# Rows of later expert items gathered by indirect transfer, expert weights loaded in slots of 2 MB

### What does this kernel compute?

```python
def moe_swiglu(xn, w_router, w_gate, w_up, w_down):     # xn: 256 tokens x 1024
    logits = jnp.einsum('nd,de->ne', xt, w_router, preferred_element_type=jnp.float32)
    top_vals, top_idx = lax.top_k(logits, TOP_K)        # 2 of 8 experts for each token
    gates = jax.nn.softmax(top_vals, axis=-1)
...
    def expert_block(args):
        xb, e = args
        hb = jax.nn.silu(xb @ w_gate[e]) * (xb @ w_up[e])   # 1024 -> 3584
        return hb @ w_down[e]                               # 3584 -> 1024
...
    out = jnp.zeros((N, D), jnp.float32).at[slot_tok].add(
        ys.astype(jnp.float32) * slot_gate[:, None])
```

### Which lines change?

The normalized tokens are written once to DRAM by GpSimd (`row_store`, 1 MB). For items 2 and later TensorE no longer gathers: it multiplies `sel` with the token numbers to get a column of row numbers (`number_rows`), VectorE copies it to `row_of` as integers, GpSimd fetches the rows with an indirect transfer into `xn`, and TensorE turns them with 8 transposes (`turn_rows`). Item 1 is gathered as before, with its columns placed 128 apart. The one-hots of the next full item are made a step earlier. The weights of the experts lie in DRAM so that two units are 16384 B in a row for each partition; one transfer of 2 MB loads both, with one semaphore, once both places are free. The last five dense units are loaded by three transfers in place of five.

```diff
--- before.py
+++ after.py
@@ -135,7 +136,7 @@
 def expert_units(a):
 
     gate, up, down = (a[f"moe_w_{n}"][0] for n in ("gate", "up", "down"))
-    out = np.empty((E, 2 * len(moe_plan()), P, UNIT), np.float32)
+    out = np.empty((E, len(moe_plan()), P, SLOT), np.float32)
     for e in range(E):
         for i, (kind, step, q) in enumerate(moe_plan()):
             w = min(CHUNK, (FE - 2 * CHUNK * step) // 2)
@@ -146,7 +147,7 @@
                     n = UNIT // (2 * w)
                     k = (2 * q + half) * n * P
                     block = columns((gate if kind == "g" else up)[e, k:k + n * P], step * 2 * CHUNK, 2 * w)
-                out[e, 2 * i + half] = block.reshape(P, UNIT)
+                out[e, i, :, half * UNIT:(half + 1) * UNIT] = block.reshape(P, UNIT)
     return out
 
 
@@ -257,8 +258,12 @@
         ctl_f = sb("ctl_f", [P, ITEMS + 1])
         ctl = sb("ctl", [P, ITEMS + 1], I32)
         cur = sb("cur", [P, 2 * TB])
+        token_id = sb("token_id", [P, TB])
+        row_of = sb("row_of", [P, 2], U32)
         selT = sb("selT", [P, TB, P], F32R)
         gate_s = sb("gate_s", [P, 1])
+
+        row_store = nc.dram_tensor("row_store", (SEQ, D), F32).ap()
         ps = ctx.enter_context(nc.psum_tensor("ps", [P, 8, BANK], F32))
 
 
@@ -359,6 +364,9 @@
         rw_h_ready, rw_l_ready, logitT_psum, logitT_ready, logits_ready, gap_ready, gap_exp, chosen, ranked, items_ready = map(sem, (
             "rw_h_ready", "rw_l_ready", "logitT_psum", "logitT_ready", "logits_ready", "gap_ready", "gap_exp", "chosen", "ranked", "items_ready"))
         cur_place_ready = sem("cur_place_ready")
+        rows_stored, rows_psum, rows_wanted, rows_asked = map(sem, (
+            "rows_stored", "rows_psum", "rows_wanted", "rows_asked"))
+        rows_in = [sem(f"rows_in{i}") for i in range(2)]
         cur_ready, sel_ready, selT_psum, selT_ready, gathered, gh_ready, gl_ready, y_hi_ready, y_ready, scattered = map(sem, (
             "cur_ready", "sel_ready", "selT_psum", "selT_ready", "gathered", "gh_ready", "gl_ready",
             "y_hi_ready", "y_ready", "scattered"))
@@ -385,30 +393,29 @@
 
             def load_item(pair, odd, e):
                 one = bass.ds(e, 1)
-                for i, (kind, step, q) in enumerate(MOE):
+                for i in range(G_ITEM):
                     s = moe_slot[i]
-                    for half in range(2):
-                        u = 2 * i + half
-                        if i >= SLOTS and odd:
-                            sp.wait_ge(unit_used, 2 * U_ITEM * pair + (U0 + U_ITEM + u - 2 * SLOTS + 1))
-                        elif i >= SLOTS:
-                            sp.wait_ge(lo_done, U_ITEM * pair + (U0 + u - 2 * SLOTS + 1))
-                        elif odd:
-
-                            sp.wait_ge(lo_done, U_ITEM * pair + (U0 + U_ITEM + u - 2 * SLOTS + 1))
-                        elif not isinstance(pair, int):
-
-                            sp.wait_ge(unit_used, 2 * U_ITEM * pair + (U0 + u - 2 * SLOTS + 1))
-                        elif owner[s]:
-                            if unit_of[owner[s]][-1] in whole_units:
-                                sp.wait_ge(unit_used, unit_of[owner[s]][-1] + 1)
-                            else:
-                                sp.wait_ge(lo_done, unit_of[owner[s]][-1] + 1)
-                            if s == SLOTS - 1:
-
-                                sp.wait_ge(zl_ready, 2)
-                                sp.wait_ge(unit_used, unit_of["ro0"][-1] + 1)
-                        load_unit(s, half, expert_w[one, u].rearrange("e p n -> p (e n)"))
+                    u = 2 * i + 1
+                    if i >= SLOTS and odd:
+                        sp.wait_ge(unit_used, 2 * U_ITEM * pair + (U0 + U_ITEM + u - 2 * SLOTS + 1))
+                    elif i >= SLOTS:
+                        sp.wait_ge(lo_done, U_ITEM * pair + (U0 + u - 2 * SLOTS + 1))
+                    elif odd:
+
+                        sp.wait_ge(lo_done, U_ITEM * pair + (U0 + U_ITEM + u - 2 * SLOTS + 1))
+                    elif not isinstance(pair, int):
+
+                        sp.wait_ge(unit_used, 2 * U_ITEM * pair + (U0 + u - 2 * SLOTS + 1))
+                    elif owner[s]:
+                        if unit_of[owner[s]][-1] in whole_units:
+                            sp.wait_ge(unit_used, unit_of[owner[s]][-1] + 1)
+                        else:
+                            sp.wait_ge(lo_done, unit_of[owner[s]][-1] + 1)
+                        if s == SLOTS - 1:
+
+                            sp.wait_ge(zl_ready, 2)
+                            sp.wait_ge(unit_used, unit_of["ro0"][-1] + 1)
+                    sp.dma_start(raw[:, s, :], expert_w[one, i].rearrange("e p n -> p (e n)")).then_inc(landed[s][0], 16)
 
             load_unit(0, 0, dense_w[0])
             for half in range(2):
@@ -430,10 +437,11 @@
                 load_item(pair, 0, sp.value_load(ctl[0:1, bass.ds(pair * 2, 1)], min_val=0, max_val=E - 1))
                 load_item(pair, 1, sp.value_load(ctl[0:1, bass.ds(pair * 2 + 1, 1)], min_val=0, max_val=E - 1))
 
-            for u in range(5):
-
-                sp.wait_ge(unit_used, 2 * U_ITEM * pairs + (U0 - U_ITEM + 2 * (G_ITEM - SLOTS) + u + 1))
-                load_unit(u // 2, u % 2, dense_w[U0 + u])
+            for s, n in enumerate((2, 2, 1)):
+
+                sp.wait_ge(unit_used, 2 * U_ITEM * pairs + (U0 - U_ITEM + 2 * (G_ITEM - SLOTS) + 2 * s + n))
+                sp.dma_start(raw[:, s, 0:n * UNIT].rearrange("p (u n) -> p u n", u=n),
+                             dense_w[U0 + 2 * s:U0 + 2 * s + n].rearrange("u p n -> p u n")).then_inc(landed[s][0], 16)
             for c in range(2):
                 h = slice(c * BANK, (c + 1) * BANK)
                 for t, ready in ((1, final_ready), (0, first_final_ready)):
@@ -474,6 +482,37 @@
             pool.wait_ge(res_added, 12)
             pool.memset(xp[:, :, 0:CONV - 1], 0.0).then_inc(xp_zero, 1)
 
+            pool.iota(token_id[:], [[P, TB]], base=0, channel_multiplier=1,
+                      allow_small_or_imprecise_dtypes=True).then_inc(consts, 1)
+            pool.wait_ge(first_xn_ready, 4)
+            for t in range(TB):
+                pool.dma_start(row_store[t * P:(t + 1) * P, :], xn[:, t, :]).then_inc(rows_stored, 16)
+            pool.wait_ge(rows_stored, 16 * TB)
+
+            pool.wait_ge(gathered, 4)
+
+            def rows_of_full(n):
+
+                pool.wait_ge(rows_wanted, n - 1)
+                pool.sem_inc(rows_asked, 1)
+                pool.indirect_dma_start(xn[:, 0, :], None, row_store,
+                                        bass.IndirectOffsetOnAxis(row_of[:, 0:1], 0)).then_inc(rows_in[0], 16)
+
+            def rows_of_half(n):
+
+                pool.wait_ge(rows_wanted, n - 1)
+                pool.sem_inc(rows_asked, 1)
+                pool.indirect_dma_start(xn[0:HALF, 1, :], None, row_store,
+                                        bass.IndirectOffsetOnAxis(row_of[0:HALF, 1:2], 0)).then_inc(rows_in[1], 16)
+
+            rows_of_full(2)
+            pool.wait_ge(items_ready, 2)
+            more = pool.value_load(ctl[0:1, ITEMS:ITEMS + 1], min_val=0, max_val=EXTRA // 2)
+            pairs = pool.snap(more + E // 2)
+            with pool.Fori(1, pairs) as pair:
+                rows_of_half(pair * 2 + 1)
+                rows_of_full(pair * 2 + 2)
+
 
         @block.tensor
         def _(pe):
@@ -864,14 +903,29 @@
             def gather(n, width=P):
 
                 pe.wait_ge(sel_ready, n + 1)
-                if isinstance(n, int) and n == 0:
+                if n == 0:
                     pe.wait_ge(first_xn_ready, 4)
                 for k in range(KD):
                     for t in range(TB):
-                        mm = pe.matmul(bank(6 + k // 4, (k % 4) * width, width), xn[:, t, k * P:(k + 1) * P],
+                        mm = pe.matmul(bank(6 + k // 4, (k % 4) * P, width), xn[:, t, k * P:(k + 1) * P],
                                        sel[:, t, 0:width], start=(t == 0), stop=(t == TB - 1))
                     if k % 4 == 3:
                         mm.then_inc(gathered, 1)
+
+            def number_rows(n):
+
+                pe.wait_ge(sel_ready, n + 1)
+                for t in range(TB):
+                    mm = pe.matmul(bank(7, 0, 1), sel[:, t, :], token_id[:, t:t + 1], start=(t == 0), stop=(t == TB - 1))
+                mm.then_inc(rows_psum, 1)
+
+            def turn_rows(landed_rows, which):
+
+                pe.wait_ge(rows_in[which], landed_rows)
+                for k in range(KD):
+                    tr = pe.transpose(bank(6 + k // 4, (k % 4) * P, P), xn[:, which, k * P:(k + 1) * P], ident[:])
+                    if k % 4 == 3:
+                        tr.then_inc(gathered, 1)
 
             moe_acc = [[4, 5]]
             dense_hid = TB * FSTEPS
@@ -929,13 +983,18 @@
                         down_full(p - 1)
                     if p == (1 if first else 0):
                         turn_sel(it)
```

(34 more changed lines are left out.)

### Where does the old version spend its time?

The page is one execution under the profiler, slowest core; times in us unless marked ns, Lnnn a source line. Parts: engine busy times, 40 slices in busy tenths (PEclk is TensorE's granted clock), DMA queues, the critical chain, the costliest instruction groups (busy, mean ns, idle before and its releaser), DMA issues.

```text
span 1357.6 us, 17147 instructions
## 1 busy us (share of the span) xinstructions
PE 1309.1 (96%) x6498; PEld 944.7 (70%) x6498; DVE 779.6 (57%) x780; ACT 683.2 (50%) x764; POOL 16.0 (1%) x23
## 2 busy tenths in 40 slices
PE   8998999999999899999999999999999989999996
PEld 7776788888897778863478873468883458884355
DVE  5565554445678688860188851178861058881026
ACT  6466644443869576730267740167750146761035
POOL 2200000000000000000000000000000000000000
PEclk9999999999999999999999999999999999999998
DMA  9611944343354589999999999999999999999980
GB/s 373 252 63 61 381 186 155 125 155 140 140 191 183 218 333 361 361 351 421 422 421 421 421 411 422 420 421 421 421 421 408 420 421 421 422 420 389 421 342 32
DMA packets 61137, 433.32 MB, mean 319 GB/s; under 512 B 7280, under 2 KB 7280, under 8 KB 8960
## 3 DMA queue, kind: packets, MB, share of 16 engines
q1 hardware_dynamic: 60320, 431.09, 78.3%
q10 hardware_dynamic: 576, 1.11, 0.2%
q0 software_dynamic: 160, 0.03, 0.0%
HBM read 431.15 MB, written 1.05 MB: 318 GB/s over the span
## 4 chain that ended last, share of the span: by engine, by line
PE 81%; DMA 6%; DVE 5%; ACT 4%; issue 3%; SPq 1%; POOL 0%; DVEq 0%; ACTq 0%
PE ps L526 19%; PE ps L516 18%; PE ps L518 18%; PE ps L965 13%; PE ps L977 4%; DMA raw<-in_expert_w 3%; DMA raw<-in_dense_w 3%; DVE w_lo L1598 2%; PE ps L871 1%; PE ps L889 1%; PE ps L935 1%; PE ps L828 1%; PE ps L607 1%; PE ps L667 1%; PE ps L609 1%
## 5 line engine op out<-in xcount | busy, mean ns | idle before, releaser
L1598 DVE TENSOR_TENSOR w_lo<-raw,w_hi 128x2048 fp32r<-128x2048 f32 x169 | 379.9, 2287 | 61.3 <-ACT w_hi L1066 50.2
L1066 ACT ACTIVATE w_hi<-raw 128x2048 fp32r<-128x2048 f32 x171 | 325.9, 1918 | 89.0 <-PE ps L526 80.2
L516 PE MATMUL ps<-w_hi,xh 128*128 128x512 f32 (+1 forms) x848 | 330.1, 391 | 9.8 <-DVE xl L1603 8.8
L518 PE MATMUL ps<-w_hi,xl 128*128 128x512 f32 (+1 forms) x848 | 326.7, 387 | 0.0
L526 PE MATMUL ps<-w_lo,xh 128*128 128x512 f32 (+1 forms) x848 | 220.1, 390 | 6.7 <-DVE w_lo L1598 5.8
L965 PE MATMUL ps<-raw,w_hi_p 128*64 128x512 f32 (+1 forms) x1024 | 196.8, 541 | 0.0
L1586 DVE TENSOR_TENSOR w_lo<-raw,w_hi 128x2048 fp32r<-128x2048 f32 (+1 forms) x66 | 150.3, 2279 | 72.7 <-PE ps L526 52.4
L516 PEld LDWEIGHTS ps<-w_hi,xh 128*128 128x128 f32 x848 | 160.1, 189 | 45.4 <-issue 13.9
L526 PEld LDWEIGHTS ps<-w_lo,xh 128*128 128x128 f32 x848 | 154.7, 188 | 47.3 <-DVE w_lo L1598 14.4
L518 PEld LDWEIGHTS ps<-w_hi,xl 128*128 128x128 f32 x848 | 160.0, 189 | 31.8 <-issue 0.2
L1054 ACT ACTIVATE w_hi<-raw 128x2048 fp32r<-128x2048 f32 (+1 forms) x66 | 124.6, 1894 | 75.2 <-PE ps L526 63.8
(11 more groups left out here) (304 smaller groups left out, 1017.7 us busy)
## 6 DMA issues: line engine op xcount, KB each, us to landing
raw<-in_expert_w SPq DMA_DIRECT2D x336, 1024.0 KB, 16.9
raw<-in_dense_w SPq DMA_DIRECT2D x71, 1024.0 KB, 8.2
raw<-in_x_turned SPq DMA_DIRECT2D x2, 512.0 KB, 7.3
res<-in_x SPq DMA_DIRECT2D x2, 512.0 KB, 11.3
raw<-in_dense_w SPq DMA_DIRECT2D x2, 512.0 KB, 4.0
out<-xn SPq DMA_DIRECT2D x4, 256.0 KB, 2.5
region<-in_p_turned ACTq DMA_DIRECT2D x2, 256.0 KB, 5.7
region<-in_ln_final ACTq DMA_DIRECT2D x1, 512.0 KB, 3.3
```

The source lines that it names most:

```text
L516: pe.matmul(b, a_hi[:, k, t * P:(t + 1) * P], hi(u, off, w), start=(first and k == 0), stop=False, skip_group_check=True)
L518: pe.matmul(b, a_lo[:, k, t * P:(t + 1) * P], hi(u, off, w), start=False, stop=False, skip_group_check=True)
L1066: act.activation(w_hi[:, (U0 + u) % HI_RING, :], raw[:, s, off:off + UNIT], ACT.Copy).then_inc(hi_done, 1)
L1598: dve.tensor_tensor(w_lo[:, (U0 + u) % LO_RING, :], raw[:, s, off:off + UNIT], w_hi[:, (U0 + u) % HI_RING, :].bitcast(F32), ALU.subtract). ...
```

### How long did it take before?

| | before |
|---|---|
| median of 3 runs | 1358.32 us (1357.62 to 1358.59) |
| the profiled execution | 1359.49 us, span 1357.6 us |
| TensorE matmul busy | 1309.1 us (96%) |
| VectorE busy | 779.6 us (57%) |
| ScalarE busy | 683.2 us (50%) |
| GpSimd busy | 16.0 us (1%) |
| loaded and stored by DMA | 433.32 MB |
| expert loads | 336 of 1024.0 KB, 16.9 us from issue to landing |

### What was expected?

The loads were taken to set the end, with TensorE some 2 us behind per pair. Fetches 6.8 us, packets and completions -9 and slower stretches -4 summed to -6 us: 1352 us, range 1344 to 1362 us.

### What happened to the run time?

Change in run time: +0.25%.

The kernel after takes 1361.63 us (median of 20 runs, 1359.85 to 1365.73), the kernel before, timed beside it, 1358.71 us. The ratio is 1.0025 with a 95% interval of 1.0017 to 1.0032: slower by 2.9 us.

The account below looks back on a forecast made before the run.

Parts of the forecast that it names:

- the 14 us that TensorE saves: Seven gathers on TensorE become transposes and a numbering, 2 us less each, counting only as far as the loads allow.
- the adverse case: Packets gain nothing, fetches cost 6.8 us, waiting for 2 MB adds 1 to 2 us a pair: 1364 us; slower 0.20.
- That the loads bind: Over 684 to 895 us DMA is 100% busy; loads set the end, TensorE some 2 us behind per pair.
- The price of the fetches: Seven indirect transfers fetch 2.9 MB, costing 6.8 us more load time at 421 GB/s.
- What the packets give: Over 270 units in the saturated stretch, 16 KB packets and halved completions save 5 to 13 us, 9 in the middle.
- Halved completions: In the loads, fewer small packets (2,701 of 24,324 before), counted with larger packets in the 9 us gain.
- The 4 us of slower stretches: Stretches where loads run below 421 GB/s hold about 4 us more, which deeper requests may close.
- some eight units of queue: The median load takes 19.6 us to land, so the load queue hardly runs dry despite slots freed by two units.

### Why was the prediction wrong?

The forecast was 1352 us, 6 us faster, from this sum: the fetched rows cost 6.8 us of load time, larger packets give back 9 us, the stretches where the loads had run below their rate give 4 us, and the 14 us that TensorE saves count only as far as the loads allow. The measured time is 1361.63 us, 2.9 us slower, ratio 1.0025 (1.0017 to 1.0032).

**The main cause.** Nothing in a slot of 2 MB can be used before all of it has landed, and this kernel turns from a half item, which uses weights faster than they arrive, to a full item, whose first unit ScalarE must split before TensorE can start. With units of 1 MB ScalarE waited at most 2.8 us there; with slots of 2 MB it waits 5.3 us, TensorE stands for 3.2 us, and its clock falls. With the first six slots of each full item landing in two halves, and all the rest of the change kept, the kernel took 1358.76 us against 1358.82 us before, ratio 0.9998 (0.9989 to 1.0008): that returns 3.0 us, the whole of the 2.9 us lost within the noise. The same edit also takes away the pause of the loads at the start of the half item (425 GB/s over 806 to 860 us, where it was 407), and no run separates the two. The lower clock is not needed for a loss of this size: slots of 2 MB with the old gathers lost 3.0 us with the granted clock at 1.00. In the sum of the forecast this wait stood at nothing; it was named only in the adverse case. It explains the loss and not the missing gain: of the 6 us forecast none came even with the turn mended, and the points below say where the terms went.

**That the loads bind: right, but not the whole of it.** With the indirect gather alone in units of 1 MB, and its fetches left out, the kernel took 1358.96 us against 1357.95 us (ratio 1.0003, 0.9994 to 1.0012), though TensorE was busy 3.9 us less in the 211 us from 684 us. (In the whole change TensorE is busy 11.6 us less over 585 to 1316 us, where 14 us were forecast.) So saved TensorE work is worth nothing while the loads bind. But faster loads in slots of 2 MB with the old gathers did not help either: that kernel took 3.0 us more than before. TensorE had 3.1 us of idle time in 211 us before the change and the loads 2 us, so each side stood right behind the other. The forecast noted that (TensorE some 2 us behind the loads per pair) and then added the gain of the loads as if only that side counted.

**The price of the fetches: right in kind, small in size.** 6.8 us were forecast from bytes alone. In units of 1 MB the indirect gather made the kernel 9.7 us slower, and 1.0 us without the fetches, so they cost 8.7 us. Their packets of 4096 B took 1.2% of 690 us on the DMA engines, 8.3 us. In the whole change, leaving them out takes off only 2.0 us, with intervals that overlap, as there the waits at the turn remain and the loads have pauses to spare.

**What the packets give: about right in load time.** 9 us were forecast, from a loss of 0.02 to 0.05 us in each unit of 2.49 us that no row had shown. The rate in undisturbed stretches rose from 421 to 428 GB/s, which is 1.6%: 0.04 us a unit, or an estimated 11 us over 690 us. Halved completions, which the forecast counted in, gave nothing that shows: with packets of 8192 B and half the completions the rate stayed at 418 to 424 GB/s. The whole change with packets of 8192 B, still one transfer and one semaphore for 2 MB, was 9.7 us slower than before, so packets of 16384 B take 6.8 us off the time as long as the turn costs its 3.0 us. With the turn mended the kernel is 9.8 us below that with 8192 B. The Trainium skill (DMA: Bandwidth & Descriptors, section "Why small descriptors are slow (HBM only)") puts a fixed cost of about 3 cycles on each packet beside one for every 32 bytes, by which doubling 8192 B would give an estimated 0.6%; the measured 1.6% goes the same way and is larger. The same page's section "Where 436 GB/s comes from" names 435.2 GB/s as the ceiling of the sixteen ports, and 428 GB/s here lies just under it.

**The 4 us of slower stretches: the step that failed.** The 4 us came from the start of the half items, where the loads ran at 416, 413 and 402 GB/s. It was argued that some eight units of queue, 19.6 us from issue to landing, leave the loads hardly a pause, and that deeper requests would close the ones there were. They were not closed. In the 20 us from 806 us, where the full item has let the ring fill, the mean fell from 406 to 373 GB/s and for moments to 33 GB/s. Taken over the starts of three half items, 20 us each, and against 421 and 428 GB/s, the loads stood still for an estimated 4.4 us before and 6.3 us after. The 19.6 us were a median over two pairs: in those 20 us a load lands 9.2 us after its issue, some four units of queue, and the dense weights requested as the last half item ends land 26.0 us after. The queue is long when the ring is nearly empty and short when it is nearly full, and that phase decides. Requesting only when both places are free does not cause the pause by itself: added to the indirect gather in units of 1 MB, it gave 1366.86 us where that kernel had 1368.35 us, with overlapping intervals, and the loads kept 420 GB/s. The pause is deepest where the loads outrun TensorE the most: with slots of 2 MB and the old gathers the mean over the same 20 us was 339 GB/s. It shrank with the turn mended, where packets and stretches together gave 9.8 us of the 13 us forecast for them; as the rate alone is worth an estimated 11 us, nothing shows that would be the stretches' 4 us, though no run isolates them.

**The adverse case.** It was said that waiting for 2 MB where the half item runs short would add 1 to 2 us a pair. The measured loss at the turn is 3.0 us over four turns, some 0.7 us each, and it comes with fast loads: with packets of 8192 B the kernel took 1368.36 us, the same as in units of 1 MB (1368.35 us), although TensorE paused 3.3 us at the turn there too. The place was also wrong: splitting the last seven slots of each half item as well gave 1359.35 us, ratio 1.0006, no gain over splitting the first slots of the full item alone. The adverse sum was short in itself: 1358.3 us with 6.8 us and four times 1 to 2 us is 1369 to 1373 us, not 1364.

**The account.** The forecast was 6.8 - 9 - 4 = -6 us. The runs give 8.7 us for the fetches, 1.0 us for the rest of the new path (within the noise), -9.8 us for packets and stretches together, and 3.0 us for the turn, which is +2.9 us. Each of these is a difference of two runs and uncertain by 1 to 2 us.

What stays open: with the first slots split, the loads are busy nearly throughout and the time is that of before, so the fetches and the faster loads seem to cancel. The split kernel without the fetches, which would test that, was not run. Nor does a run show why the fetches cost 2 us more than their bytes.

### What carries over to other kernels?

When a ring buffer couples two stages of nearly equal mean rate, count the gain of a change on both sides: here neither less work for TensorE nor faster loads shortened the time alone, as the other side then set it. Larger packets raised the rate, but they came with larger transfers, and the consumer waits for the whole of each; keep the transfers small that feed the first step after the ring has run low, and large elsewhere. Read the queue's depth at its fullest and emptiest phase and not as a median, and look at every period of the ring before calling a pause new.

### What did the runs show of the hardware?

- Packet size still matters above 8 KB: 421 GB/s with packets of 8192 B and 428 GB/s with 16384 B, while half as many completion packets at 8192 B left the rate at 418 to 424 GB/s. By an estimate from the two rates a pair of 8192 B packets took 2 x 311 ns on an engine (8192 x 16 / 421) and one of 16384 B took 612 ns, 10 ns less.
- Rows of 4096 B fetched by an indirect transfer in the midst of a full load stream landed in a median of 10.4 us, against 17.4 us for the 2 MB loads on their own queue. Beside loads of 1 MB they landed in 8.8 us, against 20.6 us for the loads; there their packets took 8.3 us of the sixteen engines' time for 2.88 MB, which is 347 GB/s, and the kernel lost 8.7 us by them.
- TensorE's clock fell at a pause of 3.2 us that followed a stretch with short pauses: the granted clock was 0.76 on the mean over 890 to 897 us, a mix of its levels of 1.2 and 2.4 GHz, and eight matmuls took from 892.74 to 896.10 us, 3.4 us, where before they took from 888.54 to 890.72 us, 2.2 us. With pauses as short as in the kernel before (0.5 us and 1.3 us in this place) it stayed at 1.00. The length of the pause does not decide alone: in the whole change without its fetches it also stayed at 1.00 over 1306 to 1320 us, with a pause of 3.2 us before the first matmul at 1310.98 us.
